# Wide gate products in the first feed-forward of two transformer blocks, with the convolution split between VectorE and ScalarE

### Which function is being tuned?

```python
def conv_glu(h, w_gate, w_up, conv_w, conv_b, w_down):   # D_FF = 2816, CONV_WIDTH = 3
    S = h.shape[1]
    a = h @ w_gate
    u = h @ w_up
    pad = CONV_WIDTH // 2
    ap = jnp.pad(a, ((0, 0), (pad, pad), (0, 0)))
    c = conv_b
    for j in range(CONV_WIDTH):
        c = c + ap[:, j:j + S] * conv_w[j]
    return (jax.nn.gelu(c, approximate=False) * u) @ w_down

# second block: mod = (silu(c) @ ada_w + ada_b), which the kernel computes in pieces beside the feed-forwards
```

### Which lines change?

`is_wide` makes the gate products of the first feed-forward wide (steps after the first chunk). ScalarE copies the second half of the banks out (`low_part`), VectorE adds the first half to it (`gate_sum`), ScalarE computes the middle tap with the bias from the sum, and VectorE's convolution adds the two outer taps. The next gate product waits for the Gelu instead of the convolution. On VectorE the subtraction for the next gate chunk comes ahead of the convolution, and the modulation piece between the convolution and the gated product instead of later in the step.

```diff
-        is_wide = [(0, 1, 1), (0, 0, 1)]
+        is_wide = [(1, 1, 1), (0, 0, 1)]
...
+                def middle_tap(i):
+
+                    act.wait_ge(sem("gate_sum"), sums(f, GATE) + i + 1)
+                    for t in range(2):
+                        at = [22 * j + 2 + t for j in (1, 3)]
+                        tap, bias = (colsA[:, 2 * i + a:2 * i + a + 1] if isinstance(i, int) else colsA[:, bass.ds(2 * i + a, 1)] for a in at)
+                        a_.activation(f_t[:, t, :], f_sum[:, t, :], ACT.Identity, bias=bias, scale=tap).then_inc(sem("tap_ready"), 1)
...
                     hi(b + 5, i)
                     act.wait_ge(sem("actf_ready"), FSTEP * f + i + 1)
+                    if f == 0:
+                        middle_tap(i)
                     gate(i + 1)
...
-                    link(v_.tensor_scalar(ft, gatep[:, t, :], tap(1), tap(3), ALU.mult, ALU.add))
+                    if first:
+                        dve.wait_ge(sem("tap_ready"), 2 * i + t + 1)
+                    else:
+                        link(v_.tensor_scalar(ft, gatep[:, t, :], tap(1), tap(3), ALU.mult, ALU.add))
...
                 if is_wide[GATE][f]:
                     gate_sum(f, i)
+                lo(b + 5, i)
                 if f == 0:
                     conv(f, b + 2, i, 1)
-                lo(b + 5, i)
                 piece(f, i, 0)
+                if f == 0 and not last:
+                    piece(f, i, 1)
                 hidden(f, b + 3, i, 1)
                 if last:
                     hidden_lo(f, i, 1, 2)
...
                 if not last:
-                    piece(f, i, 1)
+                    if f:
+                        piece(f, i, 1)
                     lo(b + 7, i)
                     hidden_lo(f, i, 1)
```

More of the change, by code:

```diff
@@ L1464, in ffn @@
                     step(f, b, i)
-                links = [12, 7, 0][f]
+                links = [10, 7, 0][f]
                 chain[0] -= links * peel
```

### Where does the old version spend its time?

The page is one execution under the profiler, slowest core; times in us unless marked ns, Lnnn a source line. Parts: engine busy times, 40 slices in busy tenths (PEclk is TensorE's granted clock), DMA queues, the critical chain, the costliest instruction groups (busy, mean ns, idle before and its releaser), DMA issues.

```text
span 1008.1 us, 17772 instructions
## 1 busy us (share of the span) xinstructions
PE 970.1 (96%) x6971; PEld 900.9 (89%) x6975; DVE 818.2 (81%) x1224; ACT 513.6 (51%) x625; POOL 23.2 (2%) x19
## 2 busy tenths in 40 slices
PE   6989979999999999999999998999999999999998
PEld 6989847899999999999999998988889998888886
DVE  6797984799989889799989898888984859765655
ACT  4788255543343445644443436646556464444442
POOL 1000000200000001000000000000000010000000
PEclk9999999999999999999999999999999999999999
DMA  7763321577877766469988884553332456755541
GB/s 240 226 188 126 126 84 49 173 238 238 262 253 246 242 217 219 158 238 319 333 311 302 311 281 113 180 167 126 126 125 98 166 184 223 258 199 186 189 167 42
DMA packets 163162, 199.86 MB, mean 198 GB/s; under 512 B 13232, under 2 KB 138154, under 8 KB 163114
## 3 DMA queue, kind: packets, MB, share of 16 engines
q1 hardware_dynamic: 163114, 199.20, 59.6%
HBM read 198.13 MB, written 1.05 MB: 198 GB/s over the span
## 4 chain that ended last, share of the span: by engine, by line
PE 67%; DVE 18%; ACT 5%; issue 5%; SPq 2%; DMA 2%; POOL 0%; DVEq 0%; ACTq 0%
PE psX L1815 11%; PE psX L1850 11%; PE psX L1810 6%; PE psX L1811 6%; DVE wlo L993 4%; PE psA L1810 3%; PE psA L1815 3%; PE psA L1811 3%; ACT whi L510 2%; PE psX L1820 2%; PE psX L1878 2%; PE psX L1888 2%; PE psA L1827 2%; PE psA L1828 2%; PE psX L1822 2%
## 5 line engine op out<-in xcount | busy, mean ns | idle before, releaser
L993 DVE TENSOR_TENSOR wlo<-raw,whi 128x2048 fp32r<-128x2048 f32 x151 | 346.1, 2293 | 76.3 <-ACT whi L510 75.9
L510 ACT CAST whi<-raw 128x2048 fp32r<-128x2048 f32 x150 | 285.8, 1908 | 173.0 <-PE psA L1815 67.0
L1810 PE MATMUL psX<-hboth,whi 128*128 128x256 f32 x720 | 176.3, 285 | 0.6 <-ACT scr L611 0.6
L1811 PE MATMUL psX<-hboth,whi 128*128 128x256 f32 x720 | 174.8, 283 | 0.0
L1815 PE MATMUL psX<-hboth,wlo 128*128 128x256 f32 x1200 | 156.0, 283 | 0.0
L1815 PEld LDWEIGHTS psX<-hboth,wlo 128*128 128x128 f32 x1200 | 151.2, 192 | 2.3
L1810 PEld LDWEIGHTS psX<-hboth,whi 128*128 128x128 f32 x720 | 138.4, 192 | 1.7 <-ACT scr L611 0.8
L1811 PEld LDWEIGHTS psX<-hboth,whi 128*128 128x128 f32 x720 | 138.4, 192 | 0.3 <-issue 0.2
L1850 PE MATMUL psX<-hboth,whi 128*128 128x512 f32 x480 | 114.4, 391 | 0.0
L1373 DVE SCALAR_TENSOR_TENSOR adacc<-scr,small,adacc 128x256 f32<-128x256 f32 (+1 forms) x175 | 105.4, 602 | 5.8
L1850 PEld LDWEIGHTS psX<-hboth,whi 128*128 128x128 f32 x480 | 88.8, 188 | 17.7
(11 more groups left out here) (374 smaller groups left out, 1705.9 us busy)
## 6 DMA issues: line engine op xcount, KB each, us to landing
raw<-in_ffn_w SPq DMA_DIRECT2D x66, 1024.0 KB, 5.1
scr<-in_ada_w SPq DMA_DIRECT2D x36, 1024.0 KB, 7.2
raw<-in_w_in SPq DMA_DIRECT2D x33, 1024.0 KB, 5.7
raw<-in_w_ffn_gate SPq DMA_DIRECT2D x11, 1024.0 KB, 5.1
raw<-in_w_ffn_up SPq DMA_DIRECT2D x11, 1024.0 KB, 5.3
raw<-in_w_ffn_down SPq DMA_DIRECT2D x11, 1024.0 KB, 4.9
raw<-in_w_out SPq DMA_DIRECT2D x8, 1024.0 KB, 5.1
raw<-in_w_ple_gate SPq DMA_DIRECT2D x4, 1024.0 KB, 5.6
```

The costliest lines, as they stand in the source:

```text
L510: a_.copy(whi[b % 3][:, :], raw[b % 3][:, :]).then_inc(sem("hi_ready"), 1)
L993: v_.tensor_tensor(wlo[b % 3][:, :], raw[b % 3][:, :], whi[b % 3][:, :].bitcast(F32), ALU.subtract).then_inc(sem("lo_ready"), 1)
L1810: pe.matmul(dst, wh, xh, start=start, stop=False, skip_group_check=True)
L1811: pe.matmul(dst, wh, xl, start=False, stop=False, skip_group_check=True)
```

### How long did it take before?

| what | before |
|---|---|
| median of 3 runs | 1010.96 us |
| the profiled execution | 1009.91 us, span 1008.1 us |
| TensorE matmuls busy | 970.1 us (96%) |
| VectorE busy | 818.2 us (81%) |
| ScalarE busy | 513.6 us (51%) |
| granted TensorE clock, mean | 0.995 of full speed |

### Faster or slower?

The kernel now needs 1.7% more time.

The changed kernel takes 1027.91 us (median of 4 runs, 1027.09 to 1028.78) against 1011.87 us for the kernel before on the same chip: 1.0169 times as long, 95% interval 1.0155 to 1.0183. It is slower by about 16 us. The profiled execution took 1028.26 us with a span of 1026.4 us.

The account below looks back on a forecast made before the run. TensorE was taken to bound the first feed-forward. Wide gate products save 10 x 0.19 = 1.9 us, less an allowed stall of 0.3 us at the start; the forecast was 1009.2 us, range 1007.0 to 1011.3.

Parts of the forecast that it names:

- stall of 0.3 us: Start of the first feed-forward: operands for the next gate product ready about when it starts, 219.6 us; 0.3 us allowed.
- TensorE sets the time in this stage: First feed-forward: TensorE busy 17.00 of 17.00 us; moving work between VectorE and ScalarE gains nothing if TensorE's operands are ready.
- The wide form saves 0.19 us in each of ten products: First feed-forward's gate products on TensorE: narrow 5.76 us, wide about 5.57 us; ten change, 1.9 us less.
- VectorE's step gets 0.4 us shorter in work: VectorE, each step: two middle taps of 0.54 us go, one addition about the size of the 0.68 us product comes.
- the piece now stands ahead of the gated product, but that has a product's time to spare in the steady state: VectorE's order in first feed-forward steps: the gated product behind the moved piece still has a product's time to spare.
- The strongest way to slower: VectorE's reordered step, newly waiting for the cast behind its addition, loops at about 17.8 us: 1016 us; slower 0.10.

### Why was the prediction wrong?

The prediction said 1009.2 us (1007.0 to 1011.3), though its own terms, 1.9 us less and a stall of 0.3 us, make 1009.4 us; the kernel took 1027.91 us, 1.0169 times as long as the kernel before.

The main cause: the change moves the modulation piece ahead of the gated product, and VectorE then waits there about 3.2 us in each step for the piece's weights, because their load keeps its late place, behind that of the down chunk. Issue order, the 7.9 us to landing and VectorE's own work close a loop of 18.74 us against 17.28 us for a step before. With that one load issued earlier, and all else as in the change, the kernel took 1009.88 us (0.9995 times before); with it put directly ahead of the down chunk's load it took 1010.01 us; and with the piece moved alone in the old kernel it took 1030.00 us.

- TensorE sets the time in this stage, and work moved between VectorE and ScalarE costs nothing as long as TensorE's operands are ready. The first half was right of the kernel before; the condition was named and then checked only for the start, not for the loads.
- The wide form saves 0.19 us in each of ten products. This was right: with the load issued earlier, the step was 17.08 us instead of 17.28 us and the stage 1.7 us shorter.
- VectorE's step gets 0.4 us shorter in work. This did not matter: its time was set by waits.
- The step that failed is "the piece now stands ahead of the gated product, but that has a product's time to spare in the steady state". That step sets only VectorE's own operations, 5.0 us of piece, against the time to spare. That the piece has an operand of its own, a load of 1 MB whose release hangs on the last subtraction of the step before, was left out. Before, 9.3 us lay between its issue and its use, and it hardly showed as a wait (1.8 us in the whole stage); after, under 5 us lay between them, and VectorE waited for the weights in every step.
- The stall of 0.3 us at the start did not show: TensorE was busy throughout from 200 to 240 us.
- The strongest way to slower was said to be a VectorE loop of about 17.8 us through the cast behind its addition, 1016 us. VectorE's loop did become the limit, but through the weights. A milder loop through ScalarE is real: with the piece put back, VectorE waited 0.70 us for the Gelu and 1.11 us for a cast in each step, closed at 17.42 us, and the kernel took 1018.11 us; but against 17.28 us that is only 1.4 us in ten steps, and most of the 7 us lay at the stage's end, where TensorE waited 4.0 us for the last piece and fell to half the clock. The wide form and the moved piece thus belong together, and only the load was left at its old place.

The weights' landing time was itself part of the loop. In the changed kernel the two subtractions run back to back and release the loads of the up and the down chunk 2.3 us apart, right ahead of the piece's. The DMA's busy share over 40 slices from 280 to 320 us, changed kernel:

```profile
DMA  0000079999999999800000018999999999950000
```

All four loads of a step run in one burst of some 12 us, and the DMA is idle for the rest. At the place behind the down chunk the load landed in 7.9 us, ahead of it in 5.9 us, and issued by itself in 5.1 us. The Trainium skill, page "DMA: Bandwidth & Descriptors", section "Queues, rings and completion order", says that each DMA engine takes the descriptors of one queue in the order in which they stand there; the 2.0 us between the two orders agree with that.

Of the 16.2 us by which the stage grew, TensorE's waits for the gated product are 10.3 us. Most of the rest is at the stage's end, where the fold of the modulation on TensorE waited 4.5 us for the last piece and TensorE then ran at half the clock, 1.2 GHz, for 5.3 busy us; in the two kernels of the change with an earlier load, that wait was 0.6 us and the clock stayed at 2.4 GHz.

### What carries over to other kernels?

Before an operation is moved earlier in an engine's order, look for the load behind it: when is it issued, behind which wait and which other loads, and how long from there to landing. A load that shows no wait today says nothing of how much room it has; here 9.3 us had been enough and under 5 us were not. Where several loads of equal size are released together, put first the one that is wanted first: exchanging two neighbouring issues was worth 18 us.

### What did the hardware show beside it?

- One matmul of 512 columns comes every 0.227 us (six from 295.61 to 296.97 us in the changed kernel), two of 256 columns every 0.24 us (17.28 us for the 144 of a step in the kernel before). So the wide form saves about 5% of the time of the two.
- After 4.5 us of idleness TensorE's granted clock was half (1.2 GHz) for 5.3 us of work. With 0.6 to 0.7 us of idleness at the same place, before the change and with the load issued earlier, it stayed at full speed.
